# A hybrid block with mixture of experts: the experts' order worked out on the chip from the routing

### What does this kernel compute?

```python
D_MODEL, SEQ, N_EXPERTS, EXPERT_DIM = 1024, 256, 8, 2816

def moe_swiglu(h, router, wg, wu, wd):
    t = h.reshape(-1, shp[-1])
    logits = (t @ router).astype(F32)
    top_v, top_i = lax.top_k(logits, 2)
    top_w = jax.nn.softmax(top_v, axis=-1)
    combine = jnp.sum(jax.nn.one_hot(top_i, N_EXPERTS, dtype=F32) * top_w[..., None], axis=1)
    out = jnp.zeros_like(t)
    for e in range(N_EXPERTS):
        out = out + combine[:, e:e + 1] * ((jax.nn.silu(t @ wg[e]) * (t @ wu[e])) @ wd[e])
    return out.reshape(shp)
```

### What does the change do?

Position 0 stays expert 0. Behind it, experts of the other kind than expert 0 take positions 1, 3, 5, ... and those of the same kind 2, 4, 6, ..., as long as there are both. VectorE works the positions out with some 26 small operations (2 before) ahead of `table_ready`. `table` holds the flags and the expert's number by position. SyncE reads the number of each position's expert into a register and addresses the weights by it; VectorE does the same for the gather and the combine columns. TensorE's and ScalarE's bodies are the same as before.

```diff
         def sizes(eng, e):
-            return (eng.value_load(table[0:1, 2 * e:2 * e + 1], min_val=0, max_val=1),
-                    eng.value_load(table[0:1, 2 * e + 1:2 * e + 2], min_val=0, max_val=1))
+            return [eng.value_load(table[0:1, NE * w + e:NE * w + e + 1], min_val=0, max_val=1) for w in range(2)]
+
+        def expert_at(eng, p):
+            return eng.value_load(table[0:1, 2 * NE + p:2 * NE + p + 1], min_val=0, max_val=NE - 1)
...
-        def experts(eng, job):
+        def experts(eng, job, at=None):
             now = sizes(eng, 0)
+            which = [0] * NE
             for e in range(NE):
                 then = sizes(eng, e + 1) if e + 1 < NE else None
+                if at is not None and e + 1 < NE:
+                    which[e + 1] = at(eng, e + 1)
...
                 with eng.If(now[0]):
-                    job(e, 64)
+                    job(e, 64, *which[e:e + 2])
                 with eng.If(now[1]):
-                    job(e, ROWS)
+                    job(e, ROWS, *which[e:e + 2])
...
                     for e in range(NE):
-                        wg, wu, wd = [rows_of(w, e) for w in ("moe_w_gate", "moe_w_up", "moe_w_down")]
+                        if e == 1:
+                            sp.wait_ge(table_ready, 1)
+                        at = expert_at(sp, e) if e else 0
+                        wg, wu, wd = [rows_of(w, at) for w in ("moe_w_gate", "moe_w_up", "moe_w_down")]
...
                     if s == 2 and has_next:
-                        build_gather(j + 1, e + 1, 0.0)
+                        build_gather(j + 1, after, 0.0)
...
-                    tab = table[:, 0:2 * NE].rearrange("p (e w) -> p e w", w=2)
-                    link(v.tensor_copy(tab[:, :, 0], few))
-                    c.tell(v.tensor_copy(tab[:, :, 1], wide), table_ready)
-                    c.done()
+                    number = con("iota")[:, 0:NE]
+                    link(tt(kind[:, 1, :], few, few[:, 0:1].broadcast_to([P, NE]), ALU.is_equal))
+                    link(v.tensor_scalar(kind[:, 0, :], kind[:, 1, :], -1.0, 1.0, ALU.mult, ALU.add))
+                    link(v.memset(rank[:, :, 0:2], 0.0))
+                    for e in range(2, NE):
+                        link(tt(rank[:, :, e:e + 1], rank[:, :, e - 1:e], kind[:, :, e - 1:e], ALU.add))
+                    link(v.tensor_scalar(rank, rank, 2.0, None, ALU.mult))
+                    link(v.tensor_scalar(rank[:, 1, :], rank[:, 1, :], 1.0, None, ALU.add))
+                    link(tt(rank, rank, kind, ALU.mult))
+                    link(tt(rank[:, 0, :], rank[:, 0, :], rank[:, 1, :], ALU.add))
+                    link(v.memset(rank[:, 0, 0:1], -1.0))
+                    link(tt(pairs, bc_in(rank[:, 0, :], NE), bc(rank[:, 0, :], NE), ALU.is_lt))
+                    link(v.tensor_reduce(place, pairs, AX_X, ALU.add))
+                    link(tt(pairs, bc_in(place, NE), bc(number, NE), ALU.is_equal))
+                    for w, what in enumerate((few, wide, number)):
+                        link(tt(taken, pairs, bc_in(what, NE), ALU.mult))
+                        link(v.tensor_reduce(place, taken, AX_X, ALU.add))
+                        link(v.tensor_copy(table[:, NE * w:NE * w + NE], place))
+                    dve.sem_inc(table_ready, 1)
...
-                    more = experts(dve, lambda e, rows: expert_job(e, e, e > 0, e < NE - 1, rows))
+                    more = experts(dve, lambda p, rows, e, after=None: expert_job(p, e, p > 0, p < NE - 1, rows, after=after),
+                                   expert_at)
```

More of the change, by code:

```diff
@@ L232, in hybrid_block @@
         mat = [mat_even] * (MSTEPS - 1) + [mat_last]
+        kind, rank = [GATE[:, 2560 + 16 * i:2576 + 16 * i].rearrange("p (w e) -> p w e", w=2) for i in range(2)]
+        pairs, taken = [GATE[:, 2592 + 64 * i:2656 + 64 * i].rearrange("p (e f) -> p e f", e=NE) for i in range(2)]
+        place = GATE[:, 2720:2728]
         mgu = [mem[:, i * MSLOT:i * MSLOT + 8192].rearrange("p (k w f) -> p k w f", k=KD, w=2) for i in range(MSLOTS)]
@@ L282, in fcon @@
             return fpos if name == "pos" else fdecay[:, FILT[name][0]:FILT[name][1]]
-        table = ctx.enter_context(nc.sbuf_tensor("table", [P, 2 * NE + 2 * TURNS + 1], mybir.dt.int32))
+        table = ctx.enter_context(nc.sbuf_tensor("table", [P, 3 * NE + 2 * TURNS + 1], mybir.dt.int32))
         def con(name):
@@ L381, in sizes @@
         def sizes(eng, e):
-            return (eng.value_load(table[0:1, 2 * e:2 * e + 1], min_val=0, max_val=1),
-                    eng.value_load(table[0:1, 2 * e + 1:2 * e + 2], min_val=0, max_val=1))
+            return [eng.value_load(table[0:1, NE * w + e:NE * w + e + 1], min_val=0, max_val=1) for w in range(2)]
+        def expert_at(eng, p):
+            return eng.value_load(table[0:1, 2 * NE + p:2 * NE + p + 1], min_val=0, max_val=NE - 1)
         def any_turn(eng):
-            at = 2 * NE + 2 * TURNS
+            at = 3 * NE + 2 * TURNS
             return eng.value_load(table[0:1, at:at + 1], min_val=0, max_val=1)
         def second_turns(eng):
-            return [eng.value_load(table[0:1, 2 * NE + 2 * i:2 * NE + 2 * i + 1], min_val=0, max_val=1)
+            return [eng.value_load(table[0:1, 3 * NE + 2 * i:3 * NE + 2 * i + 1], min_val=0, max_val=1)
                     for i in range(TURNS)]
         def turn_expert(eng, i):
-            return eng.value_load(table[0:1, 2 * NE + 2 * i + 1:2 * NE + 2 * i + 2], min_val=0, max_val=NE - 1)
-        def experts(eng, job):
+            return eng.value_load(table[0:1, 3 * NE + 2 * i + 1:3 * NE + 2 * i + 2], min_val=0, max_val=NE - 1)
+        def experts(eng, job, at=None):
             now = sizes(eng, 0)
+            which = [0] * NE
             for e in range(NE):
                 then = sizes(eng, e + 1) if e + 1 < NE else None
+                if at is not None and e + 1 < NE:
+                    which[e + 1] = at(eng, e + 1)
                 if e == NE - 1:
@@ L1085, in _ @@
                     pe.wait_ge(table_ready, 1)
-                    more = experts(pe, lambda e, rows: expert_job(e, e > 0, e < NE - 1, rows))
+                    more = experts(pe, lambda e, rows, *_: expert_job(e, e > 0, e < NE - 1, rows))
                     put_back(NE - 1)
@@ L1529, in _ @@
                     act.wait_ge(table_ready, 1)
-                    more = experts(act, lambda e, rows: expert_job(e, e < NE - 1, rows))
+                    more = experts(act, lambda e, rows, *_: expert_job(e, e < NE - 1, rows))
                     with act.If(more):
@@ L2029, in build_gather, with expert_job @@
                 last.then_inc(g_ready, 1)
-            def expert_job(j, e, has_last, has_next, rows, turn=0):
+            def expert_job(j, e, has_last, has_next, rows, turn=0, after=None):
                 for s in range(MSTEPS):
@@ L2217, in _ @@
                             link(tt(before[:, w, e:e + 1], before[:, w, e - 1:e], over[:, w, e - 1:e], ALU.add))
-                    turns = table[:, 2 * NE:2 * NE + 2 * TURNS].rearrange("p (t w) -> p t w", w=2)
+                    turns = table[:, 3 * NE:3 * NE + 2 * TURNS].rearrange("p (t w) -> p t w", w=2)
                     for t in range(TURNS):
@@ L2232, in _ @@
                         if t == 0:
-                            link(v.tensor_copy(table[:, 2 * NE + 2 * TURNS:2 * NE + 2 * TURNS + 1], pe_col[:, 0:1]))
+                            link(v.tensor_copy(table[:, 3 * NE + 2 * TURNS:3 * NE + 2 * TURNS + 1], pe_col[:, 0:1]))
                     dve.sem_inc(again_ready, 1)
-                    more = experts(dve, lambda e, rows: expert_job(e, e, e > 0, e < NE - 1, rows))
+                    more = experts(dve, lambda p, rows, e, after=None: expert_job(p, e, p > 0, p < NE - 1, rows, after=after),
+                                   expert_at)
                     add_last(NE - 1, 0)
```

### Where does the old version spend its time?

One profiled execution on the slowest core, in us unless ns is written; L12 is line 12 of the kernel. 1 busy time (PEld: TensorE's weight loads), 2 busy tenths in 40 slices (PEclk: granted clock), 3 DMA queues, 4 the chain that ended last, 5 costly groups with the idle time before them and its releaser, 6 DMA issues.

```text
span 2111.8 us, 20265 instructions
## 1 busy us (share of the span) xinstructions
PE 1900.8 (90%) x8590; PEld 843.2 (40%) x8590; DVE 541.7 (26%) x1311; ACT 281.7 (13%) x655; POOL 25.6 (1%) x31
## 2 busy tenths in 40 slices
PE   5999699699999999997996888999969998789997
PEld 2455354444444544444564653233322333222222
DVE  3115465443233432003146533010101011000111
ACT  2111142211000000002112311011000011000100
POOL 0000100000000000000000000000000000000000
PEclk8999789799999999998995878999989999989999
DMA  9113231307555884422111049799999899998761
GB/s 338 60 70 134 95 120 41 109 26 259 197 201 168 277 272 154 164 60 80 47 54 40 1 143 392 278 340 389 391 391 334 305 375 393 389 394 284 269 215 40
DMA packets 227097, 437.61 MB, mean 207 GB/s; under 512 B 9640, under 2 KB 79656, under 8 KB 226856
## 3 DMA queue, kind: packets, MB, share of 16 engines
q1 hardware_dynamic: 226984, 435.99, 57.9%
HBM read 434.92 MB, written 1.05 MB: 206 GB/s over the span
## 4 chain that ended last, share of the span: by engine, by line
PE 82%; DVE 6%; SPq 4%; issue 3%; DMA 3%; ACT 1%; POOL 1%; POOLq 0%; DVEq 0%
PE bank L1009 15%; PE bank L932 14%; PE bank L497 9%; PE bank L1022 7%; PE bank L966 7%; PE bank L936 5%; SPq L1209 3%; PE bank L596 3%; PE bank L973 2%; PE bank L608 2%; PE bank L714 2%; DVE mem L1553 2%; PE bank L735 2%; DVE Y L1553 2%; DMA mem<-in_moe_w_down 1%
## 5 line engine op out<-in xcount | busy, mean ns | idle before, releaser
L932 PE MATMUL bank<-mem,X 128*64 128x512 f32 (+1 forms) x1536 | 360.2, 584 | 46.4 <-issue 42.6
L1009 PE MATMUL bank<-mem 128*128 128x512 f32 (+1 forms) x768 | 313.7, 562 | 1.5 <-ACT mem L1287 1.5
L1287 ACT ACTIVATE mem<-bank 128x256 f32<-128x256 f32 (+4 forms) x260 | 115.8, 455 | 783.8 <-PE bank L1009 319.7
L497 PE MATMUL bank<-mem 128*128 128x512 f32 (+1 forms) x512 | 208.8, 566 | 4.8 <-ACT mem L1287 4.8
L1009 PEld LDWEIGHTS bank<-mem 128*128 128x128 f32 x768 | 144.5, 192 | 147.9 <-issue 143.0
L1553 DVE TENSOR_TENSOR GATE<-GATE,bank 128x256 f32<-128x256 f32 (+1 forms) x72 | 23.9, 359 | 609.3 <-ACT GATE L1287 609.3
L932 PEld LDWEIGHTS bank<-mem,X 128*64 128x64 f32 x1536 | 93.1, 138 | 218.0 <-issue 207.6
L966 PE MATMUL bank<-mem,GATE 128*64 128x512 f32 x640 | 158.7, 606 | 3.0 <-DMA mem<-in_moe_w_down 3.0
L1022 PE MATMUL bank<-mem 128*128 128x512 f32 x352 | 158.9, 592 | 0.0
L497 PEld LDWEIGHTS bank<-mem 128*128 128x128 f32 x512 | 99.0, 196 | 105.7 <-issue 96.9
L1287 ACT ACTIVATE GATE<-bank 128x256 f32<-128x256 f32 (+2 forms) x120 | 41.3, 372 | 647.0 <-PE bank L936 310.2
(11 more groups left out here) (206 smaller groups left out, 1432.3 us busy)
## 6 DMA issues: line engine op xcount, KB each, us to landing
mem<-in_moe_w_gate SPq DMA_DIRECT2D x80, 1024.0 KB, 11.6
mem<-in_moe_w_up SPq DMA_DIRECT2D x80, 1024.0 KB, 14.0
mem<-in_moe_w_down SPq DMA_DIRECT2D x40, 2048.0 KB, 14.4
mem<-in_w_ada SPq DMA_DIRECT2D x24, 1024.0 KB, 5.3
mem<-in_w_ada SPq DMA_DIRECT2D x10, 2048.0 KB, 8.5
mem<-in_ffn_w_gate SPq DMA_DIRECT2D x20, 1024.0 KB, 5.5
mem<-in_ffn_w_up SPq DMA_DIRECT2D x20, 1024.0 KB, 8.1
mem<-in_ffn_w_down SPq DMA_DIRECT2D x20, 1024.0 KB, 10.0
```

What stands on the lines that cost most here:

```text
L497: last = mm(o, lhsT(k), rhs(k), start=(k == 0), stop=(k == KD - 1))
L932: last = mm(o[64 * h:64 * h + 64, 0:n], xe[:, k, 0:64], gu[:, k, :, n // 2 * h:n // 2 * h + n // 2], start=k == 0, stop=k == KD - 1)
L1009: last = mm(bank[4 + b][:, 0:2 * u], ht[:, k, (b0 + b) * P:(b0 + b) * P + P], gu[:, k, :, 0:u], k == 0, k == KD - 1)
L1287: return nc.scalar.activation(o, i, func, **kw)
```

### How long did it take before?

| what | value |
|---|---|
| median of 3 runs | 2108.3 us (2107.37 to 2110.43) |
| the profiled execution's own time | 2113.66 us |
| its span in the profile | 2111.8 us |
| PE busy | 1900.8 us, 90% of the span |
| DVE busy / ACT busy | 541.7 us / 281.7 us |
| weights' loads of the experts | 80 + 80 of 1024 KB and 40 of 2048 KB (full chunks) |
| first to last large-only matmul (L936) | starts from 1286.9 to 2086.1 us |

### What happened to the run time?

Faster: a run takes 1.6% less time than it did.

The changed kernel took 2076.45 us (median of 4 runs, 2075.88 to 2077.28), the one before 2107.84 us (median of 4): a ratio of 0.9843, 95% interval 0.983 to 0.9855, or 31.4 us less. 2077 us were predicted.

The account below looks back on a forecast made before the run. Large experts bound by TensorE, second small ones by an emptied weight ring; expert 0, three pairs, last small expert and tail gave 790.9 us, with +3.5 and +1 795.4, 31 us less: 2077 us, range 2067 to 2093.

Parts of the forecast that it names:

- The main step: Experts' part: with large and small in turn, DMA catches up in each large expert, so the waits for weights should go.
- Expert 0, 116.8 us, and three pairs of small and large, 198.2 us each: Experts' part: 116.8 us for expert 0, then three times 67.1 + 10.8 + 120.3 = 198.2, so 594.6 us.
- large experts would not wait for weights behind a small one: DMA delivers 0.9 of an expert in a small one's 78 us, from a ring half an expert ahead.
- A jump over two bodies ahead of each large expert, 10.8 us: Between a small and a large expert: issue of 10.7 us, summed as 10.8, falling three times instead of twice.
- The table's 24 more VectorE operations cost 5 us, of which all but 1 us hides under TensorE's gather.: Ahead of the first product: 24 operations of 0.2 us, 5 us, of which 4.4 hide under the gather: +1.
- A last small expert of 67.1 us: Last position: the small expert there takes 67.1 us, ahead of the tail.
- A jump over the last large body ahead of the last products, +3.5 us: End of the experts: TensorE jumps before putting results back; half the double jump less 2 us waited there, +3.5.
- A tail of 12.4 us, as before: End of the kernel: the tail behind the last down matmul stays 12.4 us.
- VectorE's work behind the table still ends ahead of the first product: Start of the experts' part: VectorE starts later but still ends ahead of the first product.
- The strongest counter-case: Register addresses slow SyncE's 230 issues by over 1 us each, stream below 300 GB/s, near 2150 us; slower by over 0.2%: 0.04.

Follow-up runs that it names:

- the kernel with these jumps: Changed kernel with the large body ahead of the small one in the program at positions 1, 3, 5 and 7; 2090.33 us, ratio 0.99 to the kernel before.

### Why was the prediction right?

**The main cause.** In the kernel before, the experts came as large, small, small, large, small, small, large, large. A large expert is bound by TensorE (about 119 us) and lets the ring of weights (the three slots) fill up; a small one needs 67 us of TensorE but 88 us of DMA and draws it down. Two in a row emptied it: each second small expert took 95 us, with 25.0 us of waits for weights in the two and some 9 us more in their matmuls (71 and 72 us instead of 67), which ran slowly behind the long wait (the last eight took 3.68 and 3.29 us, at granted clocks of 0.50 and 0.57, against 1.89 us at 1.00 in the last small expert after the change) and behind the jump that leads into the second small expert (the first 32 took 8.43 and 9.69 us, against 7.09). Some 3.6 of these 9 us were still there when less weight was loaded and no wait was left, so they go with the jump. With large and small in turn no wait for weights is left, and each small expert's first matmuls come straight behind a large one's. From the first product to the end this gave 36.8 us: 25.0 of waits, 8.1 of matmuls at a higher clock, 3.7 of jumps; 4.4 us were lost again ahead of the first product. Four runs show it. The order alone, written as constants into the old kernel, gave a ratio to the kernel before of 0.9811 (0.9787 to 0.9835). The whole change with the old order gave 1.0033 (1.0019 to 1.0046) and had the two stretches of 95 us again. A sixth less weight to load, in the old order, gave 0.9802 and took the same waits away; in the new order it gave 0.9827, next to the 0.9843 of the change itself.

**The total** was to fall by 31 us, and fell by 31.4 us, 0.9843 (0.983 to 0.9855). The main step, that the waits for weights go, was right. That the sum comes this close is in part luck, for its terms missed in both directions: expert 0 by +0.8 us, the three pairs by -1.9, the last small expert with the tail by -3.3, the table by +3.4, together -1.0.

- *Expert 0, 116.8 us, and three pairs of small and large, 198.2 us each.* Measured 117.6 us and 197.4, 197.5 and 197.8 us. That large experts would not wait for weights behind a small one held: the small ones draw 384 to 385 GB/s, and TensorE has no wait for a DMA in any of them.
- *A jump over two bodies ahead of each large expert, 10.8 us.* Measured 10.9 to 11.1 us, three times.
- *The table's 24 more VectorE operations cost 5 us, of which all but 1 us hides under TensorE's gather.* This step failed. TensorE's first product follows the table's last write by 9.4 to 10.3 us in all eight profiles, though the gather ends 4.4 us behind the table before and 1.1 us ahead of it after: from the gather's start to the first product the time rose from 12.5 to 16.8 us, by 4.4 us. With the order in constants and the old table it was 12.4 us. The mistake was to take the idle time behind the gather as starting there. In the kernel before, 4.4 of the 10.3 us from the table to the first product passed while the gather's matmuls still ran; in the changed kernel the gather had ended, and 9.4 us passed behind the table all the same. Between the two, TensorE's program has the loads of the flags and the jump; how the 9.4 us divide between them no run shows.
- *A last small expert of 67.1 us.* It took 64.3 us to the end of its down matmuls. The 67.1 us hold the gather of a next expert, 3.8 us of matmuls, which the last one does not have.
- *A jump over the last large body ahead of the last products, +3.5 us.* It did not show: those products started 0.8 us behind the last down matmul, right behind VectorE's copy (0.69 us). The stream of weights has ended by then (4 GB/s from 2050 to 2060 us), and with the stream all but gone the jump over two bodies cost 4.5 instead of 11.0 us; where the rest of this jump's time went no run shows.
- *A tail of 12.4 us, as before.* The 12.4 us run from the start of the last products to the end, and not from the last down matmul, as the prediction has it (14.1 us). They became 14.6 us: from the last addition to the output's store it is 2.9 us instead of 0.6 us. All four other kernels with the new table and registers show 2.9 to 3.1 us there as well, the two others with the old table 0.6 us. VectorE signals the store behind its jump over the further pass for large experts; why that takes longer now is open.
- *VectorE's work behind the table still ends ahead of the first product.* It did so in neither kernel: it ends at 1288.0 us in both, 3.0 us behind the first product before and 3.9 us after. It cost nothing, as VectorE's next work starts at 1300.0 us.

**The strongest counter-case** was that addresses from registers slow each weights' load and starve even the large experts. It did not happen. With the old order and registers a second small expert still drew 392 GB/s, as before, and in the new order the small experts draw 384 to 385 GB/s, where the first ones before had 383 and 379.

### What carries over to other kernels?

When phases that are bound by compute and phases that are bound by DMA share one ring of buffers, their order can decide at equal sums (here 1.9% of the kernel): list for each phase what it takes of either, and alternate them so that no run of DMA-bound phases outlasts the ring. Price an addition ahead of a flag by the chain from the flag to the first dependent work, not by the idle time that the busy records show. And look at how bodies lie in the program: here a path that fell through from one body into the next cost nothing, and a jump of one or two bodies 4.5 to 11 us of TensorE's time beside the full stream of weights.

### What did the hardware show beyond that?

- A jump over two bodies cost TensorE less time when less weight was loaded beside it: 11.0 us (mean of three) at 394 to 395 GB/s during the jump, 9.8 us at 382 to 384 GB/s with a sixth less weight per expert, 4.5 us at 5 to 9 GB/s. So 6.5 us go when the weights' DMAs are taken away. What the remaining 4.5 us are no run shows.
- A jump behind a large expert cost 5.3 us where falling through cost nothing, and the small expert behind it then began at a low clock: its first 32 matmuls took 9.6 instead of 7.1 us, with a granted clock of 0.75 instead of 1.00 over the first 10 us. Over the experts' part the same matmuls took 7.9 us longer in the kernel with these jumps. In the kernel before, the last eight matmuls of the first of the two second small experts, behind a wait of 9.1 us for weights, took 3.68 us at a granted clock of 0.50; the last eight down matmuls of the last small expert took 1.89 us at 1.00 after the change. The second small experts' stretches, with their waits, show a granted clock of 0.90 and 0.89 (0.88 in both with the whole change in the old order) against 1.00 and 0.99 in the small experts ahead of them in the kernel before, though part of that stands behind the jump into them.
- Addresses of weights taken from a register changed neither the rate of the stream nor the waits for it that the profiles show: in the old order a second small expert drew 392 GB/s with them and without, and TensorE waited for weights for 24.8 us in all with them and 25.0 us without.
